# GLU input in two pieces, small rows on ScalarE's queue, and slots of their own for two weight pairs in an eight-core encoder trunk

### What is the reference?

```python
for layer in range(DEPTH):                       # 2
    h = rms_norm(x, mix_norm_g[layer])
    if layer % 2 == 0:
        x = x + conv_attn_mixer(h, ...)
    else:
        x = x + gmlp_mixer(h, ...)
    h = rms_norm(x, ffn_norm_g[layer])
    x = x + conv_ffn(h, ...)                     # width 2816

def conv_attn_mixer(h, ...):
    z = h @ w_in                                 # 1024 -> 2560
    a_lin, a_gate, q, k, v = jnp.split(z, ...)   # 512 each
    a = a_lin * jax.nn.sigmoid(a_gate)           # "GLU"
    a = causal_dwconv(a, conv_w, conv_b)         # 31 taps
    a = jax.nn.silu(layer_norm(a, ...))
    o = chunked_rel_attention(q, k, v, ...)      # own chunk of 64 and 8 before
    return jnp.concatenate([a, o], axis=-1) @ w_out
```

### What was edited?

- xg is loaded in two pieces of four blocks each, and pair 0 in two halves, in the order piece, half, piece, half; the squares and the scaling wait for their piece only.
- params and live are issued from ScalarE's queue, after its fourth square.
- Four pairs instead of two have places of their own: 3, 4, 5 and 6. Pairs 5 and 6 lie where split slots 4 and 3 are later, so splits 4 and 3 wait for their last use.
- The order of loads is now pairs 0 to 4, pair 6, old rows 0 to 3, pair 5, old rows 4 to 7, pair 7.
- ScalarE splits pair 6 and the first two old blocks ahead of the last sigmoid; VectorE makes their low parts between the GLU outputs, and the five small steps of last_convs move behind the old low parts.

```diff
-EARLY = 3
+EARLY, APART = 3, 4
 def slot_of(n):
-    if n in (EARLY, EARLY + 1):
+    if EARLY <= n < EARLY + APART:
         return SLOTS + n - EARLY
     if n < FIRST_RING:
-        return SLOTS - EARLY + (n if n < EARLY else n - 2) % EARLY
+        return SLOTS - EARLY + (n if n < EARLY else n - APART) % EARLY
...
         ring += [at("ringk", r_k, [P, 2048]), at("ringv", r_v, [P, 2048])]
+        ring += [at(f"rings{i}", r_split + i * PAIR, [P, 2048]) for i in (4, 3)]
...
-                elif n >= EARLY + 2:
+                elif n >= EARLY + APART:
...
-            sp.dma_start(xgg[:], xg).then_inc(xg_in, 16)
-            load(0)
+            half_g, first = KB // 2 * GLU, ring[SLOT[0]]
+            sp.dma_start(xgg[:, 0:KB + half_g], xg[:, 0:KB + half_g]).then_inc(xg_in[0], 16)
+            sp.dma_start(first[:, 0:1024], wstream[0][:, 0:1024]).then_inc(first_in, 16)
+            sp.dma_start(xgg[:, KB + half_g:KB + 2 * half_g], xg[:, KB + half_g:KB + 2 * half_g]).then_inc(xg_in[1], 16)
+            sp.dma_start(first[:, 1024:2048], wstream[0][:, 1024:2048]).then_inc(w_in[SLOT[0]], 16)
             load(1)
-            sp.dma_start(par[:], params).then_inc(par_in, 16)
-            sp.dma_start(liveB[:], live.partition_broadcast(P)).then_inc(live_in, 16)
-            for n in range(2, T_K // 2 + 1):
+            def old_rows(i):
+                sp.dma_start(xr[:, 2 * i:2 * i + 2, :], xo[:, 2 * i:2 * i + 2, :]).then_inc(xold_in[i], 16)
+            for n in range(2, T_K // 2 - 1):
                 load(n)
-            for i in range(4):
-                sp.dma_start(xr[:, 2 * i:2 * i + 2, :], xo[:, 2 * i:2 * i + 2, :]).then_inc(xold_in[i], 16)
+            load(T_K // 2)
+            old_rows(0)
+            old_rows(1)
+            load(T_K // 2 - 1)
+            old_rows(2)
+            old_rows(3)
...
-                    landed(t // 2)
+                    if t == 0:
+                        pe.wait_ge(first_in, 16)
+                    else:
+                        landed(t // 2)
...
                 if s >= SPLIT_SLOTS:
                     act.wait_ge(w_used, T_K + s - SPLIT_SLOTS + 1)
+                elif s == 3:
+                    act.wait_ge(w_lo, 2)
+                elif s == 4:
+                    act.wait_ge(w_used, T_K)
...
-                act.wait_ge(xg_in, 16)
+                act.wait_ge(xg_in[m // 4], 16)
...
+                if m == 3:
+                    act.dma_start(par[:], params).then_inc(par_in, 16)
+                    act.dma_start(liveB[:], live.partition_broadcast(P)).then_inc(live_in, 16)
...
             for m in range(CB):
                 sigmoid(m)
                 first_tap(m)
+                if m == 2:
+                    split(0)
+                    split(1)
+                    old_high(0)
+                    old_high(1)
             act.preload_act_table_set(ROOTS)
-            split(0)
-            split(1)
-            for m in range(KB):
+            for m in range(2, KB):
                 old_high(m)
...
-                dve.wait_ge(xg_in, 16)
+                dve.wait_ge(xg_in[m // 4], 16)
...
             taps(8)
+            low(0)
+            low(1)
             glu_out(3)
             gated(3)
-            dve.wait_ge(glu, CB)
-            last_convs()
-            low(0)
-            low(1)
+            old_low(0)
             query_out(0)
+            old_low(1)
             query_out(1)
-            for m in range(KB):
+            for m in range(2, KB):
                 old_low(m)
                 if m in (2, 3):
                     query_out(m)
+            dve.wait_ge(glu, CB)
+            last_convs()
```

More of the change, by code:

```diff
@@ L296, in bank @@
             return PS[i // 2][:, i % 2 * HALF + c0:i % 2 * HALF + c1]
-        w_in = [sem(f"w_in{i}") for i in range(SLOTS + 2)]
-        w_used, w_hi, w_lo = sem("w_used"), sem("w_hi"), sem("w_lo")
+        w_in = [sem(f"w_in{i}") for i in range(SLOTS + APART)]
+        first_in, w_used, w_hi, w_lo = sem("first_in"), sem("w_used"), sem("w_hi"), sem("w_lo")
         par_in, const, live_in, ext_in = sem("par_in"), sem("const"), sem("live_in"), sem("ext_in")
-        xg_in, xold_in = sem("xg_in"), [sem(f"xold_in{i}") for i in range(4)]
+        xg_in, xold_in = [sem(f"xg_in{i}") for i in range(2)], [sem(f"xold_in{i}") for i in range(4)]
         hf_done, new_hi, new_lo, old_hi, old_lo = sem("hf_done"), sem("new_hi"), sem("new_lo"), sem("old_hi"), sem("old_lo")
```

### What does the profiler show before the change?

The page is one execution under the profiler, slowest core; times in us unless marked ns, Lnnn a source line. Parts: engine busy times, 40 slices in busy tenths (PEclk is TensorE's granted clock), DMA queues, the critical chain, the costliest instruction groups (busy, mean ns, idle before and its releaser), DMA issues.

```text
span 481.9 us, 9007 instructions; the slowest of 8 cores (478.9 to 481.9 us)
## 1 busy us (share of the span) xinstructions
PE 463.4 (96%) x3638; PEld 439.6 (91%) x3638; DVE 228.3 (47%) x676; ACT 164.0 (34%) x368; POOL 38.2 (8%) x79
## 2 busy tenths in 40 slices
PE   1999999999999999999999999999999999999997
PEld 1999997776798999999999999999999999999996
DVE  2279877777422422332233412445251565656553
ACT  4349443654242311111111331311232434434341
POOL 4000000000103930000000200000041000000000
PEclk9999999999999999999999999999999999999999
DMA  7899520412099999999999999999898699940001
GB/s 222 253 333 333 201 110 22 147 56 88 0 292 324 340 340 341 346 343 341 318 339 339 351 346 342 345 326 354 271 297 279 235 311 322 339 173 1 1 2 44
DMA packets 18042, 117.71 MB, mean 244 GB/s; under 512 B 2128, under 2 KB 2384, under 8 KB 4688
## 3 DMA queue, kind: packets, MB, share of 16 engines
q1 hardware_dynamic: 17280, 115.49, 71.2%
q10 hardware_dynamic: 720, 1.64, 1.1%
HBM read 116.59 MB, written 0.52 MB: 243 GB/s over the span
## 4 chain that ended last, share of the span: by engine, by line
PE 89%; DVE 4%; ACT 3%; DMA 2%; issue 1%; SPq 0%; DVEq 0%
PE ps L498 48%; PE ps L503 17%; PE ps L751 8%; PE ps L840 6%; PE ps L715 3%; DMA ring<-wstream 2%; DVE acc L1188 1%; PE ps L588 1%; PE ps L700 1%; PE ps L611 1%; PE ps L805 1%; PE ps L622 1%; DVE wl L1149 0%; DVE hn L1333 0%; ACT wh L903 0%
## 5 line engine op out<-in xcount | busy, mean ns | idle before, releaser
L498 PE MATMUL ps<-hn,ring 128*128 128x130 f32 (+2 forms) x1920 | 226.1, 275 | 1.5 <-issue 0.9
L498 PEld LDWEIGHTS ps<-hn,ring 128*128 128x128 f32 x1920 | 221.7, 191 | 4.0 <-issue 1.2
L1084 ACT ACTIVATE tC<-tG,par 128x132 f32<-128x132 f32 (+1 forms) x44 | 21.8, 497 | 120.5 <-DVE tG L1347 120.4
L1346 DVE TENSOR_TENSOR tG<-ps,rstdN 128x130 f32<-128x130 f32 (+1 forms) x44 | 12.9, 293 | 77.2 <-PE ps L498 77.1
L751 PE MATMUL ps<-hid,ring 128*128 128x130 f32 x352 | 42.8, 275 | 0.9 <-DVE hid L1377 0.9
L751 PEld LDWEIGHTS ps<-hid,ring 128*128 128x128 f32 x352 | 41.0, 191 | 1.1 <-issue 1.1
L1188 DVE SCALAR_TENSOR_TENSOR acc<-a,par,acc 128x132 f32<-128x132 f32 x120 | 33.7, 350 | 0.3 <-ACT acc L928 0.3
L498 PE MATMUL ps<-hf,ring 128*128 128x162 f32 (+1 forms) x128 | 20.3, 323 | 10.8 <-DMA ring<-wstream 10.8
L467 POOL TENSOR_TENSOR ssum<-ssum,sq 128x130 f32<-128x130 f32 (+1 forms) x21 | 13.3, 635 | 209.8 <-ACT sq L1067 209.0
L498 PEld LDWEIGHTS ps<-hf,ring 128*128 128x128 f32 x128 | 19.8, 214 | 10.8 <-DMA ring<-wstream 10.8
L840 PE MATMUL ps<-u,ring 128*128 128x130 f32 x256 | 28.8, 275 | 0.0
(11 more groups left out here) (197 smaller groups left out, 566.0 us busy)
## 6 DMA issues: line engine op xcount, KB each, us to landing
ring<-wstream SPq DMA_DIRECT2D x102, 1024.0 KB, 17.4
xr<-xo SPq DMA_DIRECT2D x4, 608.0 KB, 13.8
bm<-bias ACTq DMA_DIRECT2D x5, 320.0 KB, 3.1
ringk<-wstream SPq DMA_DIRECT2D x1, 1024.0 KB, 19.1
ringv<-wstream SPq DMA_DIRECT2D x1, 1024.0 KB, 21.7
bm<-bias SPq DMA_DIRECT2D x3, 320.0 KB, 19.1
xgg<-xg SPq DMA_DIRECT2D x1, 652.0 KB, 5.3
wspr<-wsp SPq DMA_DIRECT2D x1, 512.0 KB, 3.5
```

The lines of the kernel that those rows point to most:

```text
L498: mm = pe.matmul(out, weights(n, half, k), src[:, k, c0:c1], start=k == 0, stop=k == KB - 1)
L1084: act.activation(tC[:, b % 2, 0:n + 2], tG[:, b % 2, 2:n + 4], ACT.Identity, scale=col(dw + 2), bias=col(dw + 3)).then_inc(g_tap2, 1)
```

### How long did it take before?

| | |
|---|---|
| Time, median of 3 | 483.45 us |
| Profiled execution, own time | 483.66 us |
| Its span (slowest core, core 3) | 481.9 us |
| Spans of the 8 cores | 478.9 to 481.9 us |
| TensorE (PE) busy | 463.4 us, 96% |
| VectorE (DVE) busy | 228.3 us, 47% |
| ScalarE (ACT) busy | 164.0 us, 34% |
| Chain that ended last | PE 89%, DVE 4%, ACT 3%, DMA 2% |
| TensorE idle before its first matmul | 10.8 us |

### What did the forecast say?

TensorE, busy 96% of the span, was taken as the bound, so time is saved only where it stands still. 3.8 - 0.5 + 0.5, less some 0.6 for small waits, gave 3.2 us: 480.3 us, range 479.0 to 482.4.

### Did it help?

New time over old: 1.0101, so slower.

The changed kernel takes 488.42 us (median of 4 runs, 488.25 to 488.57) against 483.56 us for the kernel before: slower by 1.0%, ratio 1.0101 with a 95% interval of 1.0088 to 1.0113. The forecast was 480.3 us, faster. Some executions of these kernels ran with the cores of one die at a lower granted clock and took several per cent longer; the times given here are those of the others.

A forecast was written before the change was run, and what follows sets the result against it.

The forecast's parts named there:

- The start would come 3.8 us sooner, near 7.0 us: First matmul: needing only 0.86 MB, the first piece of xg and half of pair 0, it starts 3.8 us sooner.
- The second query pair would land near 32 us and cost a gap of 0.5 us: TensorE reaches its last query pair at 31.5 us; behind 9.5 MB of loads it lands near 32 us, costing 0.5 us.
- The small rows would overlap on another queue: DMA around 13 us: the small rows, which had cost several microseconds at 63 GB/s, should overlap on another queue.
- the rival: Small rows still choke all engines, the second query pair lands 4 to 5 us late: 484.6 us; slower given 0.07.
- The wait before the first key matmul would go: Before the first key matmul: the 0.51 us wait goes, since the key pair's low parts are ready sooner.
- All that is later moves with TensorE: After the first key matmul: everything is ordered by TensorE and moves with it; no separate size given.

### Why was the prediction wrong?

**Main cause.** The weights come through one queue in 1 MB loads, called pairs. The change loads the second pair of query weights behind the first pair of key weights and half of the old rows of x. TensorE gets through everything ahead of it and stands still until that pair lands at 38.1 us; the granted clock falls to 0.50 meanwhile, and the query pair then takes 6.5 us instead of 3.8 us. On the slowest core the balance up to the first key matmul is: 1.97 us still gained when the first query pair starts, then 4.89 us lost by the wait (the first query pair and the wait behind it take from 29.70 to 38.19 us, where the first query pair took from 31.67 to 35.27 us), then 2.01 us lost between the start of the second query pair and the first key matmul (6.27 us instead of 4.26 us, in which the old wait of 0.51 us has gone). The sum is +4.93 us, and the kernel is 4.9 us slower. With the engine kept busy by constant matmuls during the wait the kernel took 485.7 us instead of 488.4 us, which is the clock's share. With xg and the first pair whole again, so that TensorE starts later and waits less, the kernel was faster too, 486.4 us.

**A second loss, hidden behind the first.** With the second query pair put ahead of the key pair and of the old rows, and nothing else, its wait was gone, and yet the kernel took 487.1 us. ScalarE, which the change makes split the key pair ahead of the last sigmoid, stood until that pair and the first old rows had landed (36.0 us). VectorE's last GLU output and its query outputs came behind that, TensorE stood for 4.18 us before the first key matmul, and the clock fell there instead. With the query pair in front and both engines in their order of before as well, two runs took 482.2 and 484.2 us: the loss was gone. So the whole loss lies in the order of the loads and the order of the engines' work together; how the late query pair would do with the old order of the engines, no run shows.

**The start would come 3.8 us sooner, near 7.0 us.** Right: 7.07 us instead of 10.80 us on the slowest core. But this was never worth 3.8 us. The first key matmul needs some 9 MB of loads, and the splitting of weights and rows into high and low parts, and the pieces leave the size and the order of those loads as they were. With the pieces alone in the kernel before, the time stayed at 483.7 us (ratio 1.0006, 0.9995 to 1.0016): the first matmul came 2.4 us sooner on average over the cores and the first key matmul 0.7 us sooner, and on the slowest core, after a wait of 1.95 us for the third pair and at a granted clock of 0.64 and less behind it, the first key matmul came at 39.68 us (39.53 us on the slowest core of the kernel before).

**The second query pair would land near 32 us and cost a gap of 0.5 us.** This is the step that failed. It landed at 38.1 us and the gap was 4.7 us. The estimate took 2.3 MB in by 10.8 us, a steady 0.34 MB per us after that, and the pair as landed once 9.5 MB were through. Each part was too good. The stretches of the changed kernel (busy us and records of five engines, clock, DMA share, GB/s):

```profile
0.00:10.80 10.80, 3.73 (x14) 3.73 (x15) 2.20 (x8) 4.01 (x11) 4.54 (x18) 1.00 0.79 193
10.80:16.00 5.20, 4.60 (x24) 3.96 (x24) 2.76 (x8) 2.20 (x7) 0.47 (x1) 1.00 0.97 294
16.00:22.00 6.00, 5.58 (x41) 5.34 (x40) 1.45 (x5) 3.56 (x8) 0.00 (x0) 1.00 0.81 204
22.00:38.15 16.15, 11.46 (x89) 11.26 (x88) 10.86 (x30) 7.88 (x12) 0.00 (x0) 0.96 0.99 336
```

That is 2.08, 1.53, 1.22 and 5.43 MB. By 32 us only 8.2 MB were in, 1.3 MB less than the forecast needed: 3.9 us at 336 GB/s. And when the pair was complete 10.26 MB had been moved, 0.74 MB more than what stood up to it in the queue: another 2.2 us. Together 6.1 us, the whole error. A likely reading of the 0.74 MB is that some of the 16 DMA engines had run ahead into later loads while others still worked on this one. The Trainium skill, page "DMA: Bandwidth & Descriptors", section "Queues, rings and completion order", says that an issuing queue has one ring on each of the same 16 engines and that each engine takes its descriptors in ring order. The 0.74 MB beyond the load agree with that, but which engine ran ahead and which was last is not shown.

A row of the page before would have given a better date without any rate for the start. The first query pair (ringv), the last load ahead of the reordered ones in both kernels, was issued at 5.43 us and took 21.7 us:

```profile
ringv<-wstream SPq DMA_DIRECT2D x1, 1024.0 KB, 21.7
```

It landed at 27.1 us, overhang and slow stretches included. The key pair, half of the old rows and the second query pair are 3.34 MB more, 9.8 us at 0.34 MB per us: 37 us, where 38.1 us was measured. TensorE was forecast there at 31.5 us, so a wait of over 5 us could be read before the run.

**The small rows would overlap on another queue, or, as the rival, choke everything.** Neither mattered. With the small rows (params and live) back on SyncE's queue the kernel took 488.3 us, the same, and the query pair landed at 37.8 us. The slow stretch did not vanish either; on the slowest core it moved from 12 to 16 us (159 and 52 GB/s) to 16 to 22 us (204 GB/s). That the small rows made it slow is not shown either: in the kernel before, cores 0, 2 and 5 load the same rows and moved 317 GB/s or more from 12 to 14 us and from 14 to 16 us. The rival of the prediction had the right event, TensorE standing for the second query pair, for a wrong reason, and its 484.6 us had no term for the clock.

**No term for the clock.** The sum priced a wait at its length. A wait of 4.7 us cost 4.7 us and 2.65 us more: from the start of the second query pair to the first key matmul it took 6.27 us, and 3.62 us when the engine had been kept busy. That is more than half of the net loss.

**The wait before the first key matmul would go.** The 0.51 us had gone: on the slowest core the first key matmul followed the last query without a wait, and the low parts of the key pair were ready at 34.3 us instead of 38.2 us. But that was inside the time in which TensorE stood for the query pair. With that pair in front, the engines' new order brought 4.18 us of waiting to the same place, for which the forecast had no term.

**All that is later moves with TensorE.** Right on the slowest core: 4.93 us late at the first key matmul, 4.9 us late at the end.

### What carries over to other kernels?

When a load is moved back in a queue, work out its landing from a landing that the profile has, of the load just ahead of it, plus the bytes between; don't add up bytes from the start at the steady rate. An earlier start of TensorE is worth something only if the loads that its later work needs come earlier too: here the same bytes had to arrive before the first keys, and a sooner start became a longer wait. A long wait of TensorE in the middle of the work can cost its length and then half speed for a while. Loads are best queued in the order in which TensorE uses them, and an engine that prepares a later operand should not be made to wait for its load ahead of work that TensorE needs sooner.

### What did the runs show of the hardware?

The clock after a wait did not follow the length of the wait alone. In the changed kernel a core with 1.94 us of idle time ran the next pair at full speed (3.87 us) and one with 2.08 us did not (5.53 us). With the late start a core kept the clock through 2.48 us, and with the query pair in front and the engines in their order of before, a core whose wait before the first keys was 1.89 us lost it. What decides it is not shown. Useless matmuls of two constants, 4.18 us of them, were enough to keep it at 1.00.

Cores of one execution differ in when the same load lands: the second query pair came between 34.0 and 38.2 us, and since the slowest core sets the time, an average over the cores shows less than the metric: the mean span grew by 3.6 us (480.5 to 484.1 us), the slowest by 4.9 us (481.9 to 486.8 us).
